# A recurrence in pieces beside its products, and five norms tile by tile, in a two-block transformer kernel

## The chip, the cores and the metric

The kernel runs on one core of a Trainium2 chip. The metric is the device time of one execution in microseconds, taken as the median of several runs. The engines are named as the profile names them: PE (TensorE matmul), PEld (its weight load), DVE (VectorE), ACT (ScalarE), POOL (GpSimd) and SP (SyncE, which here only issues DMAs). A tile of tokens is 128 of the 512 tokens.

## What is computed

A first block and a second block follow each other on 512 tokens of width 1024, all in float32. The parts that matter here are the norms and the recurrent branch of the first block:

```python
def rmsnorm(x, g):
    y = x32 * lax.rsqrt(jnp.mean(jnp.square(x32), axis=-1, keepdims=True) + EPS)
    return y * g

def rg_lru_branch(xr, gr, conv_w, conv_b, w_a, b_a, w_x, b_x, lru_lambda):
    gate = gelu(gr)
    xc = conv_b
    for tap in range(4):                       # causal convolution over time
        xc = xc + xpad[:, tap:tap + S] * conv_w[tap]
    r = sigmoid(einsum('bsne,nef->bsnf', xblk, w_a) + b_a)   # 8 blocks of 128 channels
    i = sigmoid(einsum('bsne,nef->bsnf', xblk, w_x) + b_x)
    log_a = -8.0 * r * softplus(-lru_lambda)
    a = exp(log_a)
    b = sqrt(-expm1(2.0 * log_a)) * (i * xc)
    _, h = associative_scan(combine, (a, b))   # h[t] = a[t] h[t-1] + b[t]
    return h * gate

def first_block(x, ...):
    proj = rmsnorm(x, norm_mix_g) @ w_in       # q, k, v, xr, gr, two gates
    attn_out, rnn_out = diff_attention(q, k, v, ...), rg_lru_branch(xr, gr, ...)
    x = x + (sigmoid(g_attn) * (attn_out @ w_proj_attn) + sigmoid(g_rnn) * (rnn_out @ w_proj_rnn)) @ w_out
    return x + square(relu(rmsnorm(x, norm_mlp_g) @ w_up)) @ w_down
```

The second block has two attentions, a mixture of 32 experts and a gated last stage. Norms over the full width stand ahead of the first block's projections ("mix"), its MLP ("mlp"), the second block's projections ("ln1"), its experts ("ln2") and its last stage ("ple"): five calls.

## The kernel before

**Products.** `Gemm.phase` runs a dense product in pairs of blocks. A block is 1024 x 512 of weights, brought by SP into `weight_ring`; ACT copies each half of it to a rounded high part (L192, `split_high`), DVE takes the rest (L195, `split_low`), and PE makes three products for each piece of weights (L175). `follow` sets the order of ACT and DVE in a phase: split of the next half-blocks, then `drain` of the block that PE has finished, from its PSUM bank to SBUF (L2325 on ACT for banks 0 and 2, L2326 on DVE for banks 1 and 3). A phase is a `nc.Block`: at its end all engines meet, and the next stage begins for all of them together.

**The recurrent branch.** Two pairs of blocks give `xr` (pair 0) and `gr` (pair 1), channels on partitions, both in the buffer `XG`. Then, in a stage of its own, `lru` does the rest. DVE computes the softplus of `lru_lambda` in 18 small instructions of 128x8 (`log1p_steps` is 14 of them), convolves each block of 128 channels (L444 and three of L448), and multiplies the input gate (L441). PE makes the gate products in plain float32 (L479, L481), two a block. ACT makes the GELU of `gr`, then 16 sigmoids (L495), 8 exponentials (L503) and 8 hyperbolic tangents (L507), a square root over the whole buffer (L511). The four-times-larger elementwise steps on DVE (L458, L461, L466, L470) each cover all 4096 columns, and the scan runs in eight instructions (L468). ACT loads a table of functions ahead of each kind.

**The next phase** makes q, k and v. Beside it POOL clears rows of `expert_out` (`clear_expert_rows`: one memset and 31 DMAs), whose landing POOL waits for before the phase can end.

**A norm** (`norm_to_cols`): ACT squares four tiles with a running sum (L316), each waiting for the one before; DVE makes the four means in one instruction (L330), ACT the roots (L320), DVE the reciprocals (L332) and four scalings (L334); then PE transposes 32 pieces, column block by column block (L346), and ACT and DVE write the high and the low part of each of the eight column blocks of `hT` (L323, L338).

`Link` is a helper by which an engine waits for the end of its own last instruction.

## Time and profile before

| | |
|---|---|
| runs | 3301.35, 3324.36, 3324.56 us, median 3324.36 |
| profiled execution, its own time | 3325.41 us |
| its span in the trace | 3323.8 us |
| PE busy | 2884.8 us (87%) |
| DVE busy | 1967.0 us (59%) |
| ACT busy | 1515.1 us (46%) |
| POOL busy | 195.4 us (6%) |
| mean granted clock of TensorE | 0.894 |

The time of the profiled execution is 1.6 us above its span, and 1.05 us above the median of the runs. The granted clock is a share of 2.4 GHz: 1.00 is that level, 0.50 is 1.2 GHz. A busy share is a mean over stages with different limits; the rows below are therefore taken stage by stage.

### The profile page before, as it was taken

The page shows a single profiled execution, that of the slowest core. Times are in us where ns is not written, and L with a number is a line of the kernel's source. Part 1 is how long each engine was busy: PE and PEld are TensorE (multiplying, and loading weights), DVE is VectorE, ACT ScalarE, POOL GpSimd, SP SyncE. Part 2 cuts the span into 40 slices and gives each one's busy share as a digit, 9 for nine tenths or more (in the row PEclk, how much of TensorE's full clock was granted, in tenths as well). Part 3 has the DMA queues.
Part 4 walks back from the last instruction along what each step waited for, and adds up shares of the span by engine and source line. Part 5 has one row for each costly group of instructions (what it writes and reads, how often), then busy time and mean ns, then how long its engine had stood idle before and what let it go on. Part 6 is the DMA issues. An engine that isn't in the chain of part 4 may idle for free. (4 is left out here: it accounts for less than half of the span.)

```text
span 3323.8 us, 35846 instructions
## 1 busy us (share of the span) xinstructions
PE 2884.8 (87%) x12191; PEld 2234.5 (67%) x12191; DVE 1967.0 (59%) x2110; ACT 1515.1 (46%) x1657; POOL 195.4 (6%) x261
## 2 busy tenths in 40 slices
PE   6849689698799997978876399999999999999947
PEld 4538445487678886855556278878887888788725
DVE  2452333413342333266534399999999999999853
ACT  3332222321232222244531277777777777777722
POOL 0020000000000000021100200000000000000020
PEclk9979655699899998978986699999999999999968
DMA  4144000022122223101001499999999999999850
GB/s 161 64 165 157 26 0 0 26 89 89 51 88 90 101 102 97 46 0 52 1 1 43 197 359 372 380 375 363 377 379 366 371 378 378 365 371 381 339 191 26
DMA packets 163254, 616.17 MB, mean 185 GB/s; under 512 B 15407, under 2 KB 32513, under 8 KB 127201
## 3 DMA queue, kind: packets, MB, share of 16 engines
q1 hardware_dynamic: 142328, 549.85, 43.4%
q0 software_dynamic: 15664, 46.41, 3.8%
q10 hardware_dynamic: 5184, 18.88, 1.4%
q8 instruction: 49, 0.80, 0.1%
q14 instruction: 29, 0.23, 0.0%
HBM read 573.60 MB, written 41.45 MB: 185 GB/s over the span
## 5 line engine op out<-in xcount | busy, mean ns | idle before, releaser
L1813 PE MATMUL bank<-unit_high,hT_high 128*128 128x512 f32 x1680 | 674.7, 402 | 8.4 <-DVE hT_low L1909 6.7
L1897 DVE TENSOR_TENSOR unit_low<-weight_ring,unit_high 128x2048 fp32r<-128x2048 f32 x280 | 636.6, 2284 | 73.7 <-ACT unit_high L1971 73.6
L1814 PE MATMUL bank<-unit_low,hT_high 128*128 128x512 f32 x1680 | 664.6, 396 | 0.0
L1815 PE MATMUL bank<-unit_high,hT_low 128*128 128x512 f32 x1680 | 664.5, 396 | 0.0
L1971 ACT ACTIVATE unit_high<-weight_ring 128x2048 fp32r<-128x2048 f32 x280 | 536.4, 1917 | 246.4 <-PE bank L1815 220.7
L195 DVE TENSOR_TENSOR split_low<-weight_ring,split_high 128x2048 fp32r<-128x2048 f32 (+1 forms) x92 | 208.2, 2271 | 652.4 <-ACT split_high L192 652.4
L192 ACT ACTIVATE split_high<-weight_ring 128x2048 fp32r<-128x2048 f32 (+1 forms) x92 | 173.6, 1896 | 687.0 <-PE bank L175 632.4
L1813 PEld LDWEIGHTS bank<-unit_high,hT_high 128*128 128x128 f32 x1680 | 317.2, 189 | 93.2 <-issue 19.1
L1815 PEld LDWEIGHTS bank<-unit_high,hT_low 128*128 128x128 f32 x1680 | 316.9, 189 | 75.3
L1814 PEld LDWEIGHTS bank<-unit_low,hT_high 128*128 128x128 f32 x1680 | 317.6, 189 | 70.7
L1897 DVE TENSOR_TENSOR unit_low<-raw_units,unit_high 128x2048 fp32r<-128x2048 f32 x140 | 317.2, 2286 | 13.7 <-ACT unit_high L1971 13.7
L1971 ACT ACTIVATE unit_high<-raw_units 128x2048 fp32r<-128x2048 f32 x140 | 268.5, 1920 | 93.7 <-PE bank L1815 93.6
L175 PE MATMUL bank<-hT_high,split_high 128*128 128x512 f32 x640 | 254.8, 398 | 26.9 <-DVE split_low L195 26.9
L175 PE MATMUL bank<-hT_low,split_high 128*128 128x512 f32 x640 | 253.7, 396 | 0.0
L175 PE MATMUL bank<-hT_high,split_low 128*128 128x512 f32 x640 | 253.5, 396 | 0.0
L175 PE MATMUL bank<-split_high,hT_high 128*128 128x512 f32 (+1 forms) x320 | 125.0, 391 | 51.2 <-DVE split_low L195 51.2
L175 PEld LDWEIGHTS bank<-hT_high,split_high 128*128 128x128 f32 x640 | 122.5, 191 | 54.9 <-DVE split_low L195 27.9
L175 PEld LDWEIGHTS bank<-hT_low,split_high 128*128 128x128 f32 x640 | 122.5, 191 | 27.1
L175 PEld LDWEIGHTS bank<-hT_high,split_low 128*128 128x128 f32 x640 | 122.2, 191 | 27.1
L175 PE MATMUL bank<-split_high,hT_low 128*128 128x512 f32 (+1 forms) x320 | 124.7, 390 | 0.0
L175 PE MATMUL bank<-split_low,hT_high 128*128 128x512 f32 (+1 forms) x320 | 124.7, 390 | 0.0
L560 DVE TENSOR_REDUCE da_nmax<-bank 128x1 f32<-128x128 f32 (+3 forms) x64 | 31.5, 491 | 144.5 <-PE bank L628 144.5
(463 smaller groups left out, 4019.7 us busy)
## 6 DMA issues: line engine op xcount, KB each, us to landing
weight_ring<-in_w_up SPq DMA_DIRECT2D x226, 1024.0 KB, 6.3
weight_ring<-in_w_down SPq DMA_DIRECT2D x86, 1024.0 KB, 8.8
raw_units<-in_w_up SPq DMA_DIRECT2D x70, 1024.0 KB, 7.9
raw_units<-in_w_down SPq DMA_DIRECT2D x70, 1024.0 KB, 6.5
weight_ring<-in_w_in SPq DMA_DIRECT2D x36, 1024.0 KB, 7.4
expert_out<-expert_rows ACTq DMA_DIRECT2D x36, 512.0 KB, 7.8
expert_out<-blank_rows POOLq DMA_DIRECT2D x31, 512.0 KB, 21.3
weight_ring<-in_w_out SPq DMA_DIRECT2D x8, 1024.0 KB, 7.3
```

Source lines behind the costliest of these rows:

```text
L175: mm = pe.matmul(self.bank[4 * b + j][:, 0:width], lhsT, rhs, start=start and k == 0 and n == 0, stop=stop and k == 7 and n == 2)
L192: eng.activation(self.high[:, h, :, 0:width], raw, ACT.Copy).then_inc(self.high_ready, 1)
L195: eng.tensor_tensor(self.low[:, h, :, 0:width], raw, self.high[:, h, :, 0:width].bitcast(F32), ALU.subtract)\
L560: dve.tensor_reduce(nmax[:, (2 * q + c) % 4:(2 * q + c) % 4 + 1], S[(2 * q + c) % 4][:, 0:nk[q]], AX.X, ALU.max, negate=True).then_inc(s[" ...
L1813: pe.matmul(bk, h[:, k, :], wh, start=first, stop=False)
L1814: pe.matmul(bk, h[:, k, :], wl, start=False, stop=False)
L1815: return pe.matmul(bk, l[:, k, :], wh, start=False, stop=last)
L1897: dve.tensor_tensor(ul[:, u % SPLIT, :], raw[raw_at(i, u)], uh[:, u % SPLIT, :].bitcast(F32), ALU.subtract)\
L1971: act.activation(uh[:, u % SPLIT, :], raw[r], ACT.Copy).then_inc(s["high_ready"], 1)
```

## The change

**Norms.** Each of the five norms now goes tile by tile. ACT squares tile t into one of two buffers and takes the root of tile t-1; DVE makes mean, reciprocal and scaling of a tile before it turns to the next; PE transposes the eight pieces of a tile as soon as that tile is scaled, so its loops are exchanged.

**The recurrent branch.** The function `lru` becomes the class `Lru` with four parts. `load` brings the two gate weights by POOL's queue at the start of the product phase. `exp_of_lambda` (ACT) and `convolve` (DVE) run inside the product phase, just ahead of the drain of block 0 of pair 1; `convolve` holds all eight convolutions and the softplus. `rest` is the stage that follows: exponential, tangent, square and one-minus-square go in four pieces of two channel blocks, then roots, gating and scans in the same pieces; the GELU comes last on ACT. The scan writes `rnnT` itself. The product with the GELU leaves DVE: POOL does it in eight instructions of 128x512 at the start of the q, k, v phase, ahead of the clearing of `expert_out`. `gr` lies in the buffer `diff_out`. The phase is written out instead of looped (`unrolled=True`).

```diff
@@ norm_to_cols
-        sq = st.enter_context(nc.sbuf_tensor(name + "_sq", [P, width], F32))
+        sq = st.enter_context(nc.sbuf_tensor(name + "_sq", [P, 2, width], F32))
...
                 for t in range(TT):
-                    link(act.activation(sq[:, :], x[:, t, width_at:width_at + width], ACT.Square,
-                                        accum_out=stat[:, 0, t:t + 1]))
-
-                act.wait_ge(dve_link, 1)
-                act.activation(stat[:, 2, :], stat[:, 1, :], ACT.Sqrt).then_inc(rooted, 1)
+                    act.activation(sq[:, t % 2, :], x[:, t, width_at:width_at + width], ACT.Square,
+                                   accum_out=stat[:, 0, t:t + 1]).then_inc(act_link, 1)
+                    if t:
+                        act.wait_ge(meaned, t)
+                        act.activation(stat[:, 2, t - 1:t], stat[:, 1, t - 1:t], ACT.Sqrt).then_inc(rooted, 1)
+
+                    act.wait_ge(act_link, t + 1)
+                act.wait_ge(meaned, TT)
+                act.activation(stat[:, 2, TT - 1:TT], stat[:, 1, TT - 1:TT], ACT.Sqrt).then_inc(rooted, 1)
...
-                dve.wait_ge(act_link, TT)
-                link(dve.tensor_scalar(stat[:, 1, :], stat[:, 0, :], 1.0 / width, EPS, ALU.mult, ALU.add))
-                dve.wait_ge(rooted, 1)
-                link(dve.reciprocal(stat[:, 3, :], stat[:, 2, :]))
                 for t in range(TT):
+                    dve.wait_ge(act_link, t + 1)
+                    dve.tensor_scalar(stat[:, 1, t:t + 1], stat[:, 0, t:t + 1], 1.0 / width, EPS, ALU.mult, ALU.add)\
+                       .then_inc(meaned, 1)
+                    dve.wait_ge(rooted, t + 1)
+                    link(dve.reciprocal(stat[:, 3, t:t + 1], stat[:, 2, t:t + 1]))
                     dve.tensor_scalar(rows[:, t, 0:width], x[:, t, width_at:width_at + width], stat[:, 3, t:t + 1],
                                       None, ALU.mult).then_inc(scaled, 1)
...
-                pe.wait_ge(scaled, TT)
-                for j in range(kt):
-                    for t in range(TT):
+                for t in range(TT):
+                    pe.wait_ge(scaled, t + 1)
+                    for j in range(kt):
                         mm = pe.transpose(bank[j % 8][:, t * P:(t + 1) * P], rows[:, t, j * P:(j + 1) * P], ident[:, :])
-                    mm.then_inc(turned, 1)
+                        if t == TT - 1:
+                            mm.then_inc(turned, 1)
@@ class Lru in place of lru()
+    def load(self, pool, w_a_dram, w_x_dram):
+        pool.dma_start(self.wa[:, :, :], w_a_dram.rearrange("n e f -> e n f")).then_inc(self.s["weights"], 16)
+        pool.dma_start(self.wx[:, :, :], w_x_dram.rearrange("n e f -> e n f")).then_inc(self.s["weights"], 16)
+
+    def exp_of_lambda(self, act):
+        act.preload_act_table_set("exp_and_others")
+        act.wait_ge(self.s["abs"], 1)
+        act.activation(self.sp_t[:, 1, :], self.sp_t[:, 0, :], ACT.Exp).then_inc(self.s["exp"], 1)
+
+    def convolve(self, dve):
...
+        for n in range(KT):
+
+            dve.wait_ge(self.gemm.drained[n % 4], 2 * self.gemm.done + n // 4 + 1)
...
+            link(dve.tensor_scalar(xc[:, n, :], xr[:, n, :], w(3),
+                                   vecT[:, VAT["conv_b"] + n:VAT["conv_b"] + n + 1], ALU.mult, ALU.add))
+            for tap in (2, 1, 0):
+                back = 3 - tap
+                last = dve.scalar_tensor_tensor(xc[:, n, back:], xr[:, n, 0:SEQ - back], w(tap),
+                                                xc[:, n, back:], ALU.mult, ALU.add)
+                if tap:
+                    link(last)
+            last.then_inc(s["convolved"], 1)
+        dve.wait_ge(s["exp"], 1)
+        log1p_steps(dve, link, sp_t[:, 2, :], sp_t[:, 1, :], sp_t[:, 3, :], sp_t[:, 4, :])
...
+    def rest(self, r, i):
...
+                for c in range(KT // 2):
+                    for n in (2 * c, 2 * c + 1):
+                        act.activation(a[:, n, :], r[:, n, :], ACT.Exp, scale=sp_t[:, 3, n:n + 1])\
+                           .then_inc(s["decay_ready"], 1)
+                    act.wait_ge(s["decay_ready"], 2 * c + 2)
+                    for n in (2 * c, 2 * c + 1):
+                        act.activation(r[:, n, :], r[:, n, :], ACT.Tanh, scale=sp_t[:, 2, n:n + 1])\
+                           .then_inc(s["tanh_ready"], 1)
+                act.preload_act_table_set("sqrt_and_others")
+                for c, at in enumerate(pieces):
+                    act.wait_ge(s["one_minus"], c + 1)
+                    act.activation(r[:, at, :], r[:, at, :], ACT.Sqrt).then_inc(s["rooted"], 1)
+                act.preload_act_table_set("gelu_apprx_tanh_and_others")
+                act.activation(self.gr[:, :, :], self.gr[:, :, :], ACT.Gelu_apprx_tanh).then_inc(s["gelu"], 1)
...
+                for c, at in enumerate(pieces):
+                    dve.wait_ge(s["rooted"], c + 1)
+                    link(dve.tensor_tensor(i[:, at, :], i[:, at, :], r[:, at, :], ALU.mult))
+                    for n in (2 * c, 2 * c + 1):
+                        dve.tensor_tensor_scan(self.rnnT[:, n, :], a[:, n, :], i[:, n, :], 0.0, ALU.mult, ALU.add)\
+                           .then_inc(s["scanned"], 1)
@@ build
+            def dve_drain(dve, p, b):
+                if p == 1 and b == 0:
+                    recurrence.convolve(dve)
+                by_dve(dve, p, b)
+            gemm.phase(2, recurrent, lambda p: cols_of(hT), act_drain, dve_drain, following=block_pieces(ring, w_in), unrolled=True,
+                       meanwhile=lambda pool: recurrence.load(pool, A["w_rg_a"][0], A["w_rg_x"][0]))
...
             def clear_expert_rows(pool):
+                for n in range(KT):
+                    pool.tensor_tensor(rnnT[:, n, :], rnnT[:, n, :], gr[:, n, :], ALU.mult).then_inc(rnn_gated, 1)
+                pool.wait_ge(rnn_gated, KT)
```

Where the instructions stand, on DVE, at three places. First the end of the recurrent product phase; before, the last split is followed by the drain of pair 1, the meeting of the engines (L236) and the stage's small instructions:

```order
L195 TENSOR_TENSOR split_low<-weight_ring,split_high 128x2048 x2
L2326 COPY XG<-bank 128x512 x4
L236 UNCONDITIONAL_BRANCH
L425 UNCONDITIONAL_BRANCH
L429 TENSOR_SCALAR lru_softplus<-vecT 128x8
L430 TENSOR_TENSOR lru_softplus<-lru_softplus,vecT 128x8
...
L444 TENSOR_SCALAR lru_xc<-XG,vecT 128x512
L448 SCALAR_TENSOR_TENSOR lru_xc<-XG,vecT,lru_xc 128x511
```

The same place after, where `diff_out` is the buffer that holds `gr`:

```order
L195 TENSOR_TENSOR split_low<-weight_ring,split_high 128x2048 x2
L435 TENSOR_SCALAR lru_softplus<-vecT 128x8
L436 TENSOR_TENSOR lru_softplus<-lru_softplus,vecT 128x8
L441 TENSOR_SCALAR lru_xc<-lru_xr,vecT 128x512
L445 SCALAR_TENSOR_TENSOR lru_xc<-lru_xr,vecT,lru_xc 128x511
...
L455 TENSOR_SCALAR lru_softplus<-lru_softplus 128x8
L2335 COPY diff_out<-bank 128x512 x4
L236 UNCONDITIONAL_BRANCH
L501 UNCONDITIONAL_BRANCH
L506 TENSOR_TENSOR lru_i<-lru_i,lru_xc 128x512 x8
```

The convolutions and the softplus have moved ahead of the drain and of the meeting at L236. Second, the end of the recurrent stage; before, from the last gating to the stage's last instruction:

```order
L441 TENSOR_TENSOR lru_i<-lru_i,lru_xc 128x512 x3
L458 TENSOR_TENSOR lru_xc<-XG 128x4096
L461 SCALAR_TENSOR_TENSOR lru_r<-lru_xc,lru_r 128x4096
L466 TENSOR_TENSOR lru_i<-lru_i,lru_r 128x4096
L468 SCALAR_TENSOR_TENSOR lru_xc<-XG,lru_i 128x512 x8
L470 TENSOR_TENSOR rnnT<-lru_xc,XG 128x4096
L419 UNCONDITIONAL_BRANCH
```

The same place after; each pair of lines ahead of a "..." comes four times:

```order
L506 TENSOR_TENSOR lru_i<-lru_i,lru_xc 128x512 x8
L510 TENSOR_TENSOR lru_xc<-lru_xr 128x1024
L512 SCALAR_TENSOR_TENSOR lru_r<-lru_xc,lru_r 128x1024
...
L518 TENSOR_TENSOR lru_i<-lru_i,lru_r 128x1024
L520 SCALAR_TENSOR_TENSOR rnnT<-lru_xr,lru_i 128x512 x2
...
L462 UNCONDITIONAL_BRANCH
```

The wide instructions are in quarters, and the last of them, the product with the GELU, is gone from DVE. Third, a norm ("mix"); before:

```order
L326 UNCONDITIONAL_BRANCH
L330 TENSOR_SCALAR mix_stat<-mix_stat 128x4
L332 RECIPROCAL mix_stat<-mix_stat 128x4
L334 TENSOR_SCALAR mix_rows<-x_rows,mix_stat 128x1024 x4
L338 SCALAR_TENSOR_TENSOR hT_low<-bank,vecT,hT_high 128x512 x8
```

And after, where mean, reciprocal and scaling come four times, once for each tile:

```order
L329 UNCONDITIONAL_BRANCH
L334 TENSOR_SCALAR mix_stat<-mix_stat 128x1
L337 RECIPROCAL mix_stat<-mix_stat 128x1
L338 TENSOR_SCALAR mix_rows<-x_rows,mix_stat 128x1024
...
L342 SCALAR_TENSOR_TENSOR hT_low<-bank,vecT,hT_high 128x512 x8
```

The mean of a tile now stands behind the scaling of the tile before it.

## Rows read from the trace of the kernel before

**Rows 1.** The end of the product phase on DVE: start, us, instruction
```profile
117.27 2.29 DVE L195 TENSOR_TENSOR split_low<-weight_ring,split_high 128x2048 fp32r<-128x2048 f32 x1 [8.86 <-ACT split_high L192]
...
137.58 0.69 DVE L2326 COPY XG<-bank 128x512 f32<-128x512 f32 x1 [4.88 <-PE bank L175]
```

**Rows 2.** The recurrent stage on DVE, in order of time
```profile
140.09 0.17 DVE L352 TENSOR_SCALAR lru_softplus<-lru_softplus 128x8 f32<-128x8 f32 x1 [1.12 <-ACT lru_softplus L488]
...
143.64 0.54 DVE L444 TENSOR_SCALAR lru_xc<-XG,vecT 128x512 f32<-128x512 f32 x1
...
146.45 0.54 DVE L444 TENSOR_SCALAR lru_xc<-XG,vecT 128x512 f32<-128x512 f32 x1
...
196.65 10.03 DVE L468 TENSOR_TENSOR_SCAN lru_xc<-XG,lru_i 128x512 f32<-128x512 f32 x8
206.72 4.42 DVE L470 TENSOR_TENSOR rnnT<-lru_xc,XG 128x4096 f32<-128x4096 f32 x1
```

**Rows 3.** The recurrent stage on ACT, in order of time
```profile
138.56 1.28 ACT L486 ACT_TABLE_LOAD   x1 [3.17 <-PEq L236]
...
150.28 0.69 ACT L495 ACTIVATE lru_i<-bank,vecT 128x512 f32<-128x512 f32 x1 [0.83 <-PE bank L481]
151.14 0.69 ACT L495 ACTIVATE lru_r<-bank,vecT 128x512 f32<-128x512 f32 x1 [0.17 <-PE bank L479]
...
173.93 5.00 ACT L503 ACTIVATE XG<-lru_r,lru_softplus 128x512 f32<-128x512 f32 x8
...
188.54 3.62 ACT L511 ACTIVATE lru_r<-lru_r 128x4096 f32<-128x4096 f32 x1 [3.27 <-DVE lru_r L461]
```

**Rows 4.** The second gate product of the stage on PE
```profile
148.52 1.72 PE L481 MATMUL bank<-lru_xc,lru_wx 128*128 128x512 f32 x2
```

**Rows 5.** Stretches: length, busy us of PE, PEld, DVE, ACT, POOL; clock, DMA
```profile
146.00:150.00 4.00, 3.32 (x4) 1.48 (x5) 3.86 (x7) 0.98 (x2) 0.00 (x0) 0.51 0.00 0
150.00:160.00 10.00, 6.63 (x15) 2.40 (x14) 9.61 (x15) 4.81 (x7) 0.00 (x0) 1.00 0.00 0
```

**Rows 6.** The start of the next phase on DVE and POOL
```profile
211.94 0.95 POOL L2348 MEMSET blank_rows<- 128x1024 f32 x1 [210.24 <-POOLq L92]
...
213.96 2.29 DVE L195 TENSOR_TENSOR split_low<-weight_ring,split_high 128x2048 fp32r<-128x2048 f32 x1 [2.82 <-ACT split_high L192]
```

**Rows 7.** DVE lines of the second attention (ns min/median/max), and a POOL instruction
```profile
L1340 DVE TENSOR_TENSOR nsa_keys_rest<-ident x4: 681/681/682, 1438.7 to 1444.7; 32x512 fp32r<-32x512 f32 x4
...
L1423 DVE TENSOR_TENSOR hT_low<-ident x8: 980/983/985, 1477.8 to 1604.3; 32x512 fp32r<-32x512 f32 x8
...
1477.16 1.06 POOL L992 CAST hT_high<-hT_high 64x512 fp32r<-64x512 f32 x1 [38.78 <-DVE hT_high L1419]
```

**Rows 8.** The clearing of `expert_out`: issues on POOL, and time to landing
```profile
213.21 16.45 POOL L2351 DMA_DIRECT2D expert_out<-blank_rows  x31 [0.32 <-POOL blank_rows L2348]
...
DMA to landing us min/median/max: 3.2/21.3/38.5
```

**Rows 9.** The norm "mlp", in order of time, on ACT, DVE and PE
```profile
903.63 1.06 ACT L316 ACTIVATE mlp_sq<-x_rows 128x1024 f32<-128x1024 f32 x1
...
904.81 0.17 DVE L330 TENSOR_SCALAR mlp_stat<-mlp_stat 128x4 f32<-128x4 f32 x1 [6.29 <-ACT mlp_sq L316]
...
905.60 2.74 DVE L334 TENSOR_SCALAR mlp_rows<-x_rows,mlp_stat 128x1024 f32<-128x1024 f32 x4
908.39 6.67 PE L346 MATMUL bank<-ident,mlp_rows 128*128 128x128 f32 x32 [10.61 <-DVE mlp_rows L334]
909.55 0.69 ACT L323 ACTIVATE hT_high<-bank,vecT 128x512 fp32r<-128x512 f32 x1 [4.27 <-PE bank L346]
```

**Rows 10.** Stretches as in rows 5: a norm's transposes, and the two attentions
```profile
908.00:912.00 4.00, 3.61 (x17) 3.61 (x18) 1.87 (x4) 2.06 (x3) 0.00 (x0) 0.50 0.00 0
...
354.00:640.00 286.00, 219.84 (x592) 126.25 (x592) 109.53 (x253) 81.11 (x190) 0.00 (x0) 0.55 0.00 0
...
1420.00:1680.00 260.00, 211.24 (x939) 139.94 (x940) 159.17 (x461) 127.11 (x351) 48.96 (x62) 0.84 0.05 17
```

More of the change, by code:

```diff
@@ L474, in _ @@
                 pe.wait_ge(s["weights"], 32)
+                pe.wait_ge(s["convolved"], KT)
                 for n in range(KT):
-                    pe.wait_ge(s["convolved"], n + 1)
                     if n >= 4:
                         pe.wait_ge(s["gate_ready"], 2 * (n - 3))
-                    pe.matmul(bank[2 * (n % 4)][:, :], wa[:, n, :], xc[:, n, :], start=True, stop=True)\
+                    pe.matmul(bank[2 * (n % 4)][:, :], self.wa[:, n, :], xc[:, n, :], start=True, stop=True)\
                       .then_inc(s["gate_product"], 1)
-                    pe.matmul(bank[2 * (n % 4) + 1][:, :], wx[:, n, :], xc[:, n, :], start=True, stop=True)\
+                    pe.matmul(bank[2 * (n % 4) + 1][:, :], self.wx[:, n, :], xc[:, n, :], start=True, stop=True)\
                       .then_inc(s["gate_product"], 1)
@@ L506, in _ @@
-                for n in range(KT):
-                    act.activation(r[:, n, :], r[:, n, :], ACT.Tanh, scale=sp_t[:, 2, n:n + 1])\
-                       .then_inc(s["tanh_ready"], 1)
-                act.preload_act_table_set("sqrt_and_others")
-                act.wait_ge(s["one_minus"], 1)
-                act.activation(r[:, :, :], r[:, :, :], ACT.Sqrt).then_inc(s["rooted"], 1)
-    sem.over()
+                for c in range(KT // 2):
[6 more added lines that the diff above has]
+                           .then_inc(s["tanh_ready"], 1)
@@ L2328, in build, with tb, act_drain @@
             x[:, j, b * 512:(b + 1) * 512], bk[:, :], x[:, j, b * 512:(b + 1) * 512], ALU.add))
+        O = first.enter_context(nc.sbuf_tensor("diff_out", [P, TT, D], F32))
+        gr = O[:, :, :].rearrange("p t d -> p (t d)").rearrange("p (k s) -> p k s", k=KT)
         with ExitStack() as st:
-            XG = st.enter_context(nc.sbuf_tensor("XG", [P, 2, KT, SEQ], F32))
-            gemm.phase(2, recurrent, cols_of(hT), *copies(lambda p, b, j: XG[:, p, 4 * b + j, :]),
-                       following=block_pieces(ring, w_in))
-            lru(nc, sem, bank, vecT, XG, A["w_rg_a"][0], A["w_rg_x"][0], rnnT)
-        O = first.enter_context(nc.sbuf_tensor("diff_out", [P, TT, D], F32))
+            def tb(name, shape):
+                return st.enter_context(nc.sbuf_tensor(name, shape, F32))
+            xr, xc, wa, wx = tb("lru_xr", [P, KT, SEQ]), tb("lru_xc", [P, KT, SEQ]), tb("lru_wa", [P, KT, P]), tb("lru_wx", [P, KT, P])
+            recurrence = Lru(nc, bank, vecT, gemm, xr, gr, xc, wa, wx, tb("lru_softplus", [P, 8, KT]), rnnT)
+            by_act, by_dve = copies(lambda p, b, j: (xr, gr)[p][:, 4 * b + j, :])
+            def act_drain(act, p, b):
+                if p == 1 and b == 0:
+                    recurrence.exp_of_lambda(act)
+                by_act(act, p, b)
+            def dve_drain(dve, p, b):
+                if p == 1 and b == 0:
+                    recurrence.convolve(dve)
+                by_dve(dve, p, b)
+            gemm.phase(2, recurrent, lambda p: cols_of(hT), act_drain, dve_drain, following=block_pieces(ring, w_in), unrolled=True,
+                       meanwhile=lambda pool: recurrence.load(pool, A["w_rg_a"][0], A["w_rg_x"][0]))
+            recurrence.rest(tb("lru_r", [P, KT, SEQ]), tb("lru_i", [P, KT, SEQ]))
+            recurrence.sem.over()
         with ExitStack() as st:
```

111 lines of the change are left out of this document (39 added, 72 removed).

## The prediction, made before the changed kernel was run

> **What bounds the kernel now.** PE is busy for 87% of the span, but the change touches stretches where it is not the limit, so I read the trace by stage: the stretches first, then each stage of the change in order of time with what each engine waits for.
>
> The product phase ends when PE's last bank is drained at 137.58 + 0.69 = 138.27 us [rows 1]. DVE is nearly idle for its last 18 us: the last split ends at 117.27 + 2.29 = 119.56. The recurrent stage then runs to 206.72 + 4.42 = 211.14 [rows 2]. In it no engine is full. DVE leads first (18 small instructions from 140.09 to 143.64, then eight convolutions at 146.45 - 143.64 = 2.81 each, with the gating between them), then ACT (exponentials and tangents from 173.93), then the two hand wide instructions to each other: the root of 3.62 starts at 188.54 and DVE sits through it, and 10.03 of scans and a product of 4.42 end the stage [rows 2, 3]. A norm is a chain as well: squares, mean, root, reciprocal, four scalings, and only then PE [rows 9]. The 1360 us of the experts hold none of this.
>
> **The change part by part.** All times are on the clock of the profiled execution.
>
> *Recurrence, end of the phase.* From 119.56 DVE now does: two small instructions (0.4, at the 0.2 each that 18 in 3.55 give), eight convolutions (8 x 2.81 = 22.5), the rest of the softplus (3.55), and four copies of PSUM (4 x 0.69 = 2.8), 29.2 in all [rows 1, 2]. The phase thus ends at 148.8, 10.5 later than now, by DVE and no longer by PE. What is queued behind the convolutions on DVE is the drain of `gr`'s banks 1 and 3; PE has no further block that wants those banks, so nobody waits for it but the end of the phase. ACT's table load and small exponential sit in its idle time ahead of drains that nobody waits for. POOL's two loads of gate weights have over 70 us to land.
>
> *Recurrence, the stage.* It starts 138.56 - 138.27 = 0.29 after the phase, at 149.1 [rows 1, 3]. PE has then been idle for some 11 us. In the kernel before, the first two products after an idle time ran at a granted clock of 0.51, which is the lower level, with 1.72 us a product, and from 150 us on the clock was 1.00 [rows 4, 5]. I take the same again: 0.15 + 2 x 1.72 puts the second sigmoid at 152.7, fourteen more follow at 151.14 - 150.28 = 0.86, the pitch at which ACT and warm products keep step, and the last ends at 152.7 + 12.0 + 0.7 = 165.4 [rows 3, 4]. Table load 1.28: 166.7. Sixteen exponentials and tangents at 5.00 for eight, and four short waits between (0.1 each, estimated): 177.1. Table load: 178.4. First root, a quarter of 3.62 and 0.1 for the start: 179.4. Then DVE closes the stage: four times a product of a quarter of 4.42 (1.2 with its start) and two scans of 10.03 / 8 = 1.25, 3.7 each, 14.8: the stage ends at 194.3, against 211.14 [rows 2, 3]. **Gain 16.8 us.** Beside it lie: the gating on DVE (beside the sigmoids), the quarters of square and one-minus-square (2.4 a piece on DVE beside 2.6 on ACT; uncovered, the last piece alone would cost 2.4), and table load and GELU (1.28 + 3.62) on ACT behind the last root, ending near 187.5, 7 us before the scans do. Were there a third product at the lower clock, the gain would be 0.9 less; I take 16.0 to 17.5.
>
> *The product with the GELU on POOL.* The trace has no two-input POOL instruction. One with one input and the same 512 columns takes 1.06 [rows 7]; I bound the new ones by 0.6 and 2.1 and take 1.2, near that row, so eight take 10 us. What they move back is the clearing of `expert_out`: issued from 213.21 for 16.45, landed by 229.7 + 38.5 = 268 at the latest [rows 8], in a phase that runs to 353. It has 85 us to spare. On the path is something else: DVE's first split comes 2.0 us after POOL's start [rows 6], while POOL multiplies. The row for such a meeting: the same addition of two inputs takes 681 ns at L1340 and 980 ns at L1423, where a POOL cast is under way, 0.3 longer [rows 7]. So I take 0.5 us of delay for the first split, between 0 and one POOL instruction (2.1). The second split has ten microseconds of PE's work as its cover.
>
> The Trainium skill, page "SBUF — State Buffer", section "Who interferes with whom", states that a VectorE instruction with two inputs in SBUF and a GpSimd instruction that reads SBUF exclude each other for a whole instruction, and the second one waits. The trace agrees by the 0.3 us above. The page "GPSIMD Engine Reference", section "Performance versus the Vector engine", gives 4497 ns for an addition of 2048 columns; a quarter, 1.1 us, is an estimate for one of the eight, and by it the delay would be 0 to 1.1 instead of 0 to 2.1.
>
> *Five norms.* Take "mlp" [rows 9]. Squares come at 904.81 - 903.63 = 1.18, so the first square is done at 901.27. From a mean's start to its scaling's start, over ACT and back, are 905.60 - 904.81 = 0.79. The first root stands behind the second square (902.45), so the first scaling starts near 903.0. The mean of tile 1 waits on DVE behind that scaling (0.7): from here DVE's loop is the slowest, 0.79 + 0.7 = 1.5 a tile against 1.4 for a square and a root. The last scaling starts at 907.5 and ends at 908.2, hardly before PE's start at 908.39 now. What is won is that only the last tile's transposes are left: before, ACT's first evacuation comes 909.55 - 908.39 = 1.16 after PE's start, for four transposes; now one will do, about 0.5, so 908.7, a gain of 0.8. But the transposes ran at a granted clock of 0.50 [rows 10], 6.67 / 32 = 0.21 each: four tiles of 1.7 from 903.8 on are slower than DVE's loop, and the first transpose of the last tile is done only at 909.3, a gain of 0.3. After that ACT's eight evacuations set the pace as before. Five norms give 1.5 to 4; the row I have is at the lower clock, so I take **2 us**, near the lower end. Below, I allow a loss of 1, since each norm gets nine more small instructions with their waits.
>
> **Sum.** -16.8 - 2.0 + 0.5 = -18.3. The profiled execution, 3325.41, would become 3307.1; it lies 1.05 above the median of the runs, so the forecast is **3306 us**, 0.55% faster. Bounds of the terms: -16.0 - (-1) + 2.1 = -12.9 and -17.5 - 4 = -21.5, so 3303 to 3311.
>
> **The rivals.**
>
> *The clock of the attentions falls otherwise, faster.* One of the three runs before took 3301.35, 23 us less than the others, so the same program has a faster course. The profile shows where there is room: the first attention was granted 0.55 with PE busy for 220 of 286 us, the second 0.84 [rows 10]; both now start some 17 us earlier. If the changed kernel's usual course is the faster one, 3306 - 23 = 3283. For it: one in three runs. Against it: nothing in the change alters what PE does there. Chance 0.17.
>
> *The same, slower than before.* The second attention has PE busy for 211 of 260 us at 0.84 [rows 10]. If it were granted less, its 211 x 0.84 = 177 us of full-speed work would take longer; from a mean of 177 / (211 + 18.3) = 0.77 down the whole gain is gone. At 0.70 it is 253 us, 42 more: 3348. The first attention shows that 0.55 occurs. Against it: none of four executions before was that slow. Chance 0.06, a third of it beyond 1%.
>
> *The gate products stay at the lower clock.* PE is idle longer ahead of them. All sixteen at 1.72 take 27.5 instead of 3.4 + 12.0: 12 us of the gain go, 3318. Against it: in the stage before the clock was 1.00 from 150 us on with PE busy for two thirds [rows 5], and now it is fuller. Chance 0.10.
>
> *The convolutions do not fit beside the products.* If they ran slower beside PE's work, the end of the phase would move: at 5.1 instead of 2.81 each nothing is left. Against it: DVE's copies in that phase take 0.69 like other 512-column instructions. 3315 to 3325, chance 0.04.
>
> **How the numbers follow.** The forecast has 0.63. The bound of 1%, about what a measurement of this kernel can tell from no change, lies at 3291 and 3358. Below 3291 is nearly all of the first rival: 0.16. Above 3358 a third of the second: 0.02. The rest, 0.82, is within 1%. The range of 8 in 10 must hold the forecast with its bounds, the third rival (3318) and part of the first, whose own time is 3283: 3280 to 3321.
>
> **What would show it.** Right, if in the changed profile DVE goes from the last split straight through eight convolutions of 2.8 and ends the phase 10 to 11 us after PE's last product; if the stage lasts about 45 us instead of 73; if the last scans run back to back with no wait for a root; if POOL's eight products end well ahead of the phase; and if ACT's first evacuation in each norm comes about 0.3 to 0.8 earlier after the first square. Wrong, if the gate products come at 1.72 throughout, if a split of the next phase waits for POOL by more than one instruction, or if the attentions or the experts, which the change does not touch, differ by more than the sum itself.

## The result, and the profile after

The changed kernel takes 3300.22 us in the median of 12 runs (3261.5 to 3306.06), the kernel before 3321.53 in 12 runs beside them. The ratio is 0.9928, with a 95% interval of 0.99 to 0.9956: faster by 0.7%, within the 1% of the kernel before to which the prediction gave 0.82, and 5.8 us below the forecast of 3306. The profiled execution took 3300.27 us with a span of 3298.7, against 3325.41 and 3323.8, so the span is 25.1 us shorter. I split that by landmarks: the stretch from the end of DVE's last split of the recurrent product phase to ACT's first split for q, k and v, and for each norm the stretch from ACT's table load to ACT's first instruction of the next stage.

| us | before | after | norms alone | recurrence alone |
|---|---|---|---|---|
| recurrent stretch | 92.46 | 75.02 | 92.47 | 75.10 |
| five norms | 90.22 | 80.37 | 80.27 | 90.01 |
| first attention | 265.4 | 265.3 | 265.1 | 247.9 |
| MLP | 355.3 | 356.3 | 356.4 | 355.3 |
| between the norms "ln1" and "ln2" | 468.8 | 471.7 | 471.5 | 468.8 |
| experts | 1447.5 | 1445.4 | 1445.4 | 1447.5 |

So -17.44 from the recurrence, -9.85 from the norms and +0.44 at the start of the q, k, v phase; all else adds +1.7.

The recurrence of the changed kernel on DVE, and where it meets the next phase (start, us, instruction; the same places as [rows 1, 2, 6]):

```profile
116.00 2.29 DVE L195 TENSOR_TENSOR split_low<-weight_ring,split_high 128x2048 fp32r<-128x2048 f32 x1 [8.86 <-ACT split_high L192]
...
118.49 0.55 DVE L441 TENSOR_SCALAR lru_xc<-lru_xr,vecT 128x512 f32<-128x512 f32 x1
...
138.78 2.32 DVE L445 SCALAR_TENSOR_TENSOR lru_xc<-lru_xr,vecT,lru_xc 128x511 f32<-128x511 f32 x3
...
144.56 2.48 DVE L2335 COPY diff_out<-bank 128x512 f32<-128x512 f32 x4
...
178.38 1.23 DVE L518 TENSOR_TENSOR lru_i<-lru_i,lru_r 128x1024 f32<-128x1024 f32 x1 [1.07 <-ACT lru_r L497]
...
190.11 2.34 DVE L520 TENSOR_TENSOR_SCAN rnnT<-lru_xr,lru_i 128x512 f32<-128x512 f32 x2
195.25 6.02 DVE L195 TENSOR_TENSOR split_low<-weight_ring,split_high 128x2048 fp32r<-128x2048 f32 x2 [2.80 <-ACT split_high L192]
```

From 118.29 DVE goes without a gap through eight convolutions of 2.82, the softplus and four copies to 147.04. From 178.38 to 192.45 it goes through multiplications and scans without waiting for a root; the gap of 3.27 of [rows 3] is gone. The two splits of the next phase, 4.50 together before, take 6.02, since POOL multiplies then. ACT, PE and POOL of the same stretch (the same places as [rows 3, 4, 6]):

```profile
147.33 1.28 ACT L477 ACT_TABLE_LOAD   x1 [13.22 <-PEq L236]
...
151.30 0.69 ACT L481 ACTIVATE lru_i<-bank,vecT 128x512 f32<-128x512 f32 x1 [1.02 <-PE bank L472]
...
163.50 0.69 ACT L481 ACTIVATE lru_i<-bank,vecT 128x512 f32<-128x512 f32 x1 [0.17 <-PE bank L472]
...
193.31 3.71 ACT L192 ACTIVATE split_high<-weight_ring 128x2048 fp32r<-128x2048 f32 x2 [7.20 <-PEq L92]
```

```profile
147.51 2.04 PE L470 MATMUL bank<-lru_xc,lru_wa 128*128 128x512 f32 x2 [11.25 <-PEq L236]
149.35 1.92 PE L472 MATMUL bank<-lru_xc,lru_wx 128*128 128x512 f32 x2
151.06 1.25 PE L470 MATMUL bank<-lru_xc,lru_wa 128*128 128x512 f32 x2
...
198.04 0.79 PE L175 MATMUL bank<-split_high,hT_high 128*128 128x512 f32 x1 [34.58 <-DVE split_low L195]
```

```profile
193.34 14.07 POOL L2374 TENSOR_TENSOR rnnT<-rnnT,diff_out 128x512 f32<-128x512 f32 x8 [150.24 <-POOLq L92]
```

The norm "mlp", on ACT, PE and DVE (the same place as [rows 9]):

```profile
879.99 1.28 ACT L313 ACT_TABLE_LOAD   x1 [20.76 <-PEq L236]
...
884.75 5.66 PE L350 MATMUL bank<-ident,mlp_rows 128*128 128x128 f32 x32 [5.77 <-DVE mlp_rows L338]
887.85 0.75 DVE L338 TENSOR_SCALAR mlp_rows<-x_rows,mlp_stat 128x1024 f32<-128x1024 f32 x1
889.68 4.73 ACT L326 ACTIVATE hT_high<-bank,vecT 128x512 fp32r<-128x512 f32 x8 [2.06 <-PE bank L350]
890.40 5.36 DVE L342 SCALAR_TENSOR_TENSOR hT_low<-bank,vecT,hT_high 128x512 fp32r<-128x512 f32 x8 [1.80 <-ACT hT_high L326]
896.12 1.91 ACT L192 ACTIVATE split_high<-weight_ring 128x2048 fp32r<-128x2048 f32 x1 [1.70 <-PEq L305]
```

The same writing of `hT` in the kernel before, where the table load stood at 898.79:

```profile
910.40 0.69 ACT L323 ACTIVATE hT_high<-bank,vecT 128x512 fp32r<-128x512 f32 x1 [0.17 <-PE bank L346]
...
910.27 6.53 DVE L338 SCALAR_TENSOR_TENSOR hT_low<-bank,vecT,hT_high 128x512 fp32r<-128x512 f32 x8 [1.93 <-ACT hT_high L323]
```

The first evacuation, ACT's first copy of a column block out of PSUM, comes 889.68 - 879.99 = 9.69 after the table load, against 10.76. And the eight follow faster: before, the second to the seventh each waited 0.17 for PE, whose four transposes a column block take 0.85 at the lower clock; now nothing separates them on ACT (0.6 each), and DVE's eight take 5.36 instead of 6.53. 1.07 + 1.17 = 2.24 is this norm's gain (18.36 to 16.13).

Stretches of the changed kernel (length, busy us of PE, PEld, DVE, ACT, POOL; clock, DMA), the last one the first attention from table load to table load; then the kernel before:

```profile
147.40:151.00 3.60, 3.49 (x4) 1.51 (x5) 0.00 (x0) 1.90 (x2) 0.00 (x0) 0.50 0.00 0
151.00:164.00 13.00, 12.46 (x29) 5.29 (x27) 4.85 (x7) 10.12 (x15) 0.00 (x0) 0.98 0.00 0
900.40:908.40 8.00, 8.00 (x24) 6.37 (x25) 2.15 (x1) 0.00 (x0) 0.00 (x0) 0.66 0.60 199
336.37:601.68 265.31, 214.77 (x560) 121.40 (x560) 97.07 (x244) 72.14 (x182) 0.00 (x0) 0.55 0.00 0
```

```profile
354.40:619.75 265.35, 214.67 (x560) 121.22 (x560) 97.04 (x244) 72.28 (x182) 0.00 (x0) 0.55 0.00 0
921.44:929.44 8.00, 8.00 (x28) 6.50 (x29) 2.15 (x1) 0.00 (x0) 0.00 (x0) 0.79 0.57 203
```

Both profiled executions had the first attention at the same clock, so their spans compare fairly. The 8 us at the start of the MLP's products show one price of the new norm: its transposes end earlier ahead of the products, so PE idles 10.0 us there instead of 6.37, and the clock of those 8 us is 0.66 instead of 0.79. That is 8 x 0.13 = 1.0 us of full-speed work, the MLP's +1.0.

### The profile page after: what moved, and what is told of

Its sections match the earlier page's. It is cut to its first block and busy times, and to the rows that moved or that the text cites. A ratio compares the mean times of both kernels' runs of the same rounds, so it can differ in the third digit from the quotient of the medians.

```text
span 3298.7 us, 35886 instructions
## 1 busy us (share of the span) xinstructions
PE 2886.3 (87%) x12191; PEld 2237.9 (68%) x12191; DVE 1967.5 (60%) x2148; ACT 1514.5 (46%) x1675; POOL 209.3 (6%) x271
## 5 line engine op out<-in xcount | busy, mean ns | idle before, releaser
L1822 PEld LDWEIGHTS bank<-unit_high,hT_high 128*128 128x128 f32 x1680 | 318.1, 189 | 90.0 <-issue 16.8
```

The costliest lines, as they stand in the source:

```text
L1822: pe.matmul(bk, h[:, k, :], wh, start=first, stop=False)
```

## The experiments

**The two halves of the change.** The norms alone are the kernel before with the changed `norm_to_cols`; the recurrence alone is the changed kernel with the old one.

```diff
@@ norms_only, against before (and reversed for recurrence_only, against the changed kernel)
-                pe.wait_ge(scaled, TT)
-                for j in range(kt):
-                    for t in range(TT):
+                for t in range(TT):
+                    pe.wait_ge(scaled, t + 1)
+                    for j in range(kt):
...
```

> The kernel before with the five norms tile by tile, the recurrent branch as before. By the trace after, a norm (from ACT's table load to ACT's first instruction of the next stage) takes 15.9 to 16.3 us against 17.8 to 18.4, 9.9 us for the five. If the two halves of the change are independent, this kernel gains 9 to 11 us against before, with the recurrent stretch (end of DVE's last split to ACT's first split of the next phase) at 92.5 as before. The forecast's own term for the norms, 2 us, would leave each at 17.5 to 18.

> The changed kernel with the norms of before. If the halves are independent: recurrent stretch 75.0 us as in the changed kernel (92.5 before), the norms at 17.8 to 18.4, and 16 to 18 us less than before over the whole. Rival: part of the norms' gain comes from what the recurrence left in the clock or in the queues; then the norms are shorter than before here too.

Measured: norms 3314.4 us (10 runs), ratio 0.9976 [0.9949, 1.0003]; recurrence 3298.22 (10 runs), ratio 0.9951 [0.9924, 0.9977]. The table above has their stages. The medians are 9.1 and 25.3 below the kernel before on that chip (3323.49 in 22 runs); the interval of the norms holds 1, so what the norms give is read from the stretches and not from the runs. Each half moves its own stretch by the same amount as in the whole change, so they do not touch each other. The +1.0 of the MLP, the +2.7 between "ln1" and "ln2" and the -2.1 of the experts come with the norms and not with the recurrence. The 25.3 is more than the 16 to 18 expected; the execution that was profiled of the recurrence alone had a shorter first attention:

```profile
336.75:584.66 247.91, 193.73 (x560) 110.43 (x560) 96.86 (x244) 72.15 (x182) 0.00 (x0) 0.62 0.00 0
```

**Which part of the recurrence pays.** All eight convolutions go back into the stage, each gate product waiting for its own; or six stay in the phase, as many as end before PE's last product, and two and the softplus go into the stage.

```diff
@@ none_in_phase (0) and six_in_phase (6), against the changed kernel
-        for n in range(KT):
+        for n in range(6):
             dve.wait_ge(self.gemm.drained[n % 4], 2 * self.gemm.done + n // 4 + 1)
...
@@ rest
-                pe.wait_ge(s["convolved"], KT)
                 for n in range(KT):
+                    pe.wait_ge(s["convolved"], n + 1)
...
+                for n in range(6, KT):
+                    self.block(dve, link, n)
+                self.softplus(dve, link)
```

> The changed kernel with all eight convolutions and the softplus back in the stage, ahead of the gating, while PE takes each block as soon as it is convolved; only the two smallest instructions stay in the product phase. Theory 1: putting all eight beside the products buys nothing by itself, since it pushes the end of the phase back by 10.5 us while in the stage the convolutions run beside gate products and sigmoids: the last sigmoid ends within 2 us of where it does now, and the recurrent stretch is 74 to 78 us against 75.0. Theory 2: hiding 22.5 us of convolutions under the products is the main gain: the stretch goes back to 85 us or more.

> The changed kernel with six convolutions in the product phase, as many as DVE's idle time before PE's last product holds (18.7 us for 0.4 + 6 x 2.81 = 17.3), and two with the softplus in the stage, beside the first gate products. Theory 1: the phase ends with PE again, about 9 us earlier, and PE finds six blocks ready: the recurrent stretch falls from 75.0 to 65 to 68 us. Theory 2 (what is hidden counts, and two fewer are hidden): the stretch grows by up to 2 x 2.81 + 3.55 = 9 us.

Measured: with none in the phase the stretch is 74.85, with all eight 75.02, with six 63.85, less than the 65 to 68 expected. The ratios to before are 0.9921 [0.9889, 0.9952] in 7 runs and 0.9879 [0.981, 0.9948] in 4. The medians, 3284.47 and 3287.74, do not show the difference of the stretches, since they mix executions: the first attention took 241 us in the profiled execution without convolutions in the phase and 263 in the one with six. Among runs whose mean granted clock lies between 0.895 and 0.898, the first kernel took 3299.59 to 3303.84 and the second 3286.76 to 3289.15.

Moving all eight beside the products bought nothing. It takes 22.5 us out of the stage but lets the phase end 10 us later, leaves PE idle for 11.25 ahead of sixteen gate products, and has these end no sooner: with none in the phase, the sigmoids keep nearly up with DVE's convolutions. That kernel on DVE, and its last sigmoid on ACT, 44.8 after the last split (45.9 in the changed kernel):

```profile
137.06 0.69 DVE L2349 COPY diff_out<-bank 128x512 f32<-128x512 f32 x1 [4.91 <-PE bank L175]
138.42 0.55 DVE L440 TENSOR_SCALAR lru_xc<-lru_xr,vecT 128x512 f32<-128x512 f32 x1 [0.67 <-DVEq L236]
...
163.09 0.69 ACT L491 ACTIVATE lru_i<-bank,vecT 128x512 f32<-128x512 f32 x1 [0.17 <-PE bank L482]
```

The same run shows a gain that the prediction did not name. In the kernel before, too, all eight convolutions stand in the stage, but there the last sigmoid ends 53.1 after the last split. On DVE a multiplication of the input gate between two convolutions and the two behind the last one, and on ACT that sigmoid:

```profile
152.08 0.68 DVE L441 TENSOR_TENSOR lru_i<-lru_i,lru_xc 128x512 f32<-128x512 f32 x1
...
169.77 1.41 DVE L441 TENSOR_TENSOR lru_i<-lru_i,lru_xc 128x512 f32<-128x512 f32 x2
...
171.93 0.69 ACT L495 ACTIVATE lru_i<-bank,vecT 128x512 f32<-128x512 f32 x1 [0.17 <-PE bank L481]
```

The convolutions began there 24.1 after the last split, behind the softplus, and ended at 50.2, with five multiplications of 0.72 between them. With none in the phase they begin at 19.5, ahead of the softplus, and end at 42.0 with nothing between them. That order gives 4.6 + 3.6 = 8.2 us, which is what the last sigmoid gains.

With six, the phase ends at 137.84, 19.6 after the last split where the kernel before took 18.7, and the gate products start at the higher clock; PE's first ones, and the stretch around them:

```profile
138.31 1.10 PE L480 MATMUL bank<-lru_xc,lru_wa 128*128 128x512 f32 x2 [1.96 <-PEq L236]
139.24 1.02 PE L482 MATMUL bank<-lru_xc,lru_wx 128*128 128x512 f32 x2
```

```profile
138.10:141.00 2.90, 2.69 (x7) 1.29 (x8) 2.73 (x5) 2.66 (x3) 0.00 (x0) 1.00 0.00 0
```

Of its 11.2 us, 9.2 are the earlier end of the phase (19.6 after the last split instead of 28.75: two convolutions and the softplus, 2 x 2.82 + 3.54) and 2.0 the start at the higher clock.

**The order and the statistics of the norm, apart.** The first keeps the tile-by-tile statistics and lets PE go by columns again; the second keeps one mean for four tiles and has PE go by tiles.

```diff
@@ column_order, against the changed kernel (one_mean_tile_order: the reverse, against before)
-                for t in range(TT):
-                    pe.wait_ge(scaled, t + 1)
-                    for j in range(kt):
+                pe.wait_ge(scaled, TT)
+                for j in range(kt):
+                    for t in range(TT):
...
```

> The changed kernel with the transposes of each norm in the old order, column block by column block, so that PE starts only when all four tiles are scaled; mean, root and scaling stay tile by tile. Theory 1 (the norms gain mostly because PE's transposes no longer pace the evacuations): the eight evacuations of ACT go back from 0.6 to the 0.85 us pitch of four transposes, and a norm takes 17 to 17.5 us, against 15.9 to 16.3 changed and 17.8 to 18.4 before. Theory 2 (the statistics by tile are the gain, the order of the transposes is not): 15.9 to 16.5, as in the changed kernel.

> The kernel before with only PE's two loops exchanged in each norm: a tile is transposed as soon as it is scaled, but means, roots and reciprocals are made for all four tiles together as before. Theory 1, sharpened: the order helps only when PE starts early; here PE starts 7.6 us after the table load instead of 9.6 and needs some 5.5 to 6.7 us to the last tile's first transpose, so ACT's evacuations start 1 to 2 us later than before but run at 0.6: a norm of 17.5 to 18.7 us, about as before. Rival (the halves simply add): 1.2 us less than before, 16.6 to 17.2.

Measured in one profiled execution each: the five norms take 84.28 with the statistics alone (-5.94 against before) and 96.28 with the order alone (+6.06); with both -9.85. Neither part explains the whole, and the order by itself loses. PE and ACT of the norm "mlp", first the columns (table load at 863.38), then the tiles with one mean (901.55):

```profile
872.04 5.46 PE L350 MATMUL bank<-ident,mlp_rows 128*128 128x128 f32 x32 [9.67 <-DVE mlp_rows L338]
873.19 0.69 ACT L326 ACTIVATE hT_high<-bank,vecT 128x512 fp32r<-128x512 f32 x1 [2.19 <-PE bank L350]
874.05 0.69 ACT L326 ACTIVATE hT_high<-bank,vecT 128x512 fp32r<-128x512 f32 x1 [0.17 <-PE bank L350]
...
875.75 3.00 ACT L326 ACTIVATE hT_high<-bank,vecT 128x512 fp32r<-128x512 f32 x5 [0.17 <-PE bank L350]
```

```profile
909.16 5.99 PE L346 MATMUL bank<-ident,mlp_rows 128*128 128x128 f32 x32 [8.63 <-DVE mlp_rows L334]
914.42 4.74 ACT L323 ACTIVATE hT_high<-bank,vecT 128x512 fp32r<-128x512 f32 x8 [6.39 <-PE bank L346]
```

By columns the first evacuation comes 9.81 after the table load and three stand at PE's pitch of 0.85 before the clock rises (0.50 up to 875, 0.86 in the 2.5 us behind). By tiles with one mean the eight take 4.74, but the first must wait for 24 transposes of other tiles and comes at 12.87. Only where the first tiles' transposes lie beside the later tiles' statistics are both had: 9.69 and 4.73. The start of the MLP tells the same two apart: by columns PE idles 7.00 ahead of it, the clock of its first 8 us is 0.70 and the MLP takes 356.0; by tiles with one mean PE idles 9.99, the clock is 0.64 and the MLP takes 356.4, though this norm is the longest of all. So that price goes with the idle time ahead of the products and not with a short norm.

**The product with the GELU.** Once on DVE at the end of the stage, once on POOL behind the 31 DMAs of the clearing.

```diff
@@ gelu_product_on_dve (in rest), against the changed kernel; POOL's loop goes
+                dve.wait_ge(s["scanned"], KT)
+                dve.wait_ge(s["gelu"], 1)
+                dve.tensor_tensor(self.rnnT[:, :, :], self.rnnT[:, :, :], self.gr[:, :, :], ALU.mult).then_inc(s["input_gated"], 1)
@@ pool_products_late (in clear_expert_rows): POOL's loop stands here
+                for n in range(KT):
+                    pool.tensor_tensor(rnnT[:, n, :], rnnT[:, n, :], gr[:, n, :], ALU.mult).then_inc(rnn_gated, 1)
+                pool.wait_ge(rnn_gated, KT)
                 pool.wait_ge(blank_written, 16 * (ITEMS - SEQ * TOPK // P))
```

> The changed kernel with the product of scan and GELU as one DVE instruction at the end of the recurrent stage, and none on POOL. If taking it off DVE is worth its length less the meeting on SBUF: the recurrent stretch is 79.4 us (75.0 + 4.4), and PE's first product of the next phase comes 4.3 us after the phase's start instead of 4.7, 4.0 us lost in all. Rival (DVE has room there, as the GELU ends 6 us ahead of the scans): less than 2 us lost.

> The changed kernel with POOL's eight products behind the clearing of the rows of the expert output, instead of ahead of it. If the two first splits of the next phase on DVE (6.0 us for two, 4.5 before) wait for POOL's reads: 4.5 again, and PE's first product 4.3 us after the start of the phase instead of 4.7. Rival (the lengthening is from the new place of the buffers or from something else at the phase's start): 6.0 and 4.7 stay.

Measured in one profiled execution each: on DVE the stretch is 79.78, 4.8 longer than 75.02, and the pair of splits is back at 4.49. Late on POOL the stretch is 75.38, the pair 4.49 and the first product comes 4.29 after the phase's start, as before. So the +0.44 at the phase's start is the meeting of POOL and DVE. The late placement only moves that meeting, though. POOL, DVE and PE of that kernel:

```profile
211.05 10.04 POOL L2378 TENSOR_TENSOR rnnT<-rnnT,diff_out 128x512 f32<-128x512 f32 x8
213.66 9.58 DVE L195 TENSOR_TENSOR split_low<-weight_ring,split_high 128x2048 fp32r<-128x2048 f32 x1 [13.74 <-ACT split_high L192]
224.80 2.29 DVE L195 TENSOR_TENSOR split_low<-weight_ring,split_high 128x2048 fp32r<-128x2048 f32 x1 [1.56 <-ACT split_high L192]
236.74 2.29 DVE L195 TENSOR_TENSOR split_low<-weight_ring,split_high 128x2048 fp32r<-128x2048 f32 x1 [8.46 <-ACT split_high L192]
...
223.29 0.50 PE L175 MATMUL bank<-split_high,hT_high 128*128 128x512 f32 x1 [0.48 <-DVE split_low L195]
```

The third split takes 9.58 instead of 2.29 and ends 2.15 after POOL's last product; PE waits 0.48 for it, and a later split comes 11.94 after its predecessor where 11.20 is the pitch of the others. The q, k, v phase takes 143.6, against 143.1 in the changed kernel and 142.5 without any product in it. In its second profile the changed kernel takes 142.6, where the kernel before takes 142.4: there only 0.2 of the 0.44 is left at the end of the phase.

**Six convolutions in the phase, and the products late.** Both edits together, with the changed kernel run again on the same chip.

> The version that the runs so far point to: six convolutions in the product phase, two with the softplus in the stage, and POOL's products behind the clearing of the expert rows. Expected by its parts: recurrent stretch 63.9 us, PE's first product of the next phase 4.3 us after its start, norms 80.3 us for five: 11.6 us less than the changed kernel and some 38 less than before, a ratio to before near 0.989, where the executions share the same granted clock in the first attention. If the two edits collide (POOL's products now later, beside later splits), the stretch of the q, k, v phase grows by more than 1 us instead.

> The changed kernel itself, beside the version above on the same chip, to see its executions and the length of its first attention once more. If the two courses of the runs are those of the first attention: its times again lie in two groups 17 to 25 us apart, with the mean granted clock near 0.895 in the one and above 0.90 in the other; the ratio to before is 0.990 to 0.9956. If the courses were the change's own, before would not show them on this chip.

Measured: 3291.28 us (7 runs), ratio to before 0.9905 [0.987, 0.994]; the changed kernel again 3297.93 (12 runs), 0.9921 [0.9895, 0.9946]. The stretch is 63.88, as with six alone, and the first product comes at 4.29. The q, k, v phase is 143.7 long, with a split of 9.29 in it, and 143.6 with six alone: the 0.44 was given back inside the phase. The medians differ by 6.6, less than the 11.2 of the stretches (75.10 in the changed kernel's second profile); the profiled execution had the longest first attention of all, 267.97. The runs of the changed kernel lie in two groups, 3274.60 to 3285.54 and 3296.47 to 3304.02, and those of the kernel before as well.

**The product on DVE beside the next phase's products.** With six convolutions in the phase, DVE multiplies behind its first drain of q, k and v, where it waits for ACT anyway. The phase is written out instead of looped for this.

```diff
@@ six_and_beside, against six_in_phase; POOL's loop goes
+            def drain_and_gate(dve, p, b):
+                by_dve(dve, p, b)
+                if p == 0 and b == 0:
+                    dve.tensor_tensor(rnnT[:, :, :], rnnT[:, :, :], gr[:, :, :], ALU.mult).then_inc(rnn_gated, 1)
```

> Six convolutions in the product phase as before, and the product with the GELU (one DVE instruction of 4.42 us) behind DVE's first drain in the q, k, v phase, no longer on POOL. Where the products stood late on POOL, the third split of that phase took 9.3 to 9.6 us instead of 2.29 and the phase lasted 143.6 to 143.7; with no product in the phase at all it lasted 142.5. Theory A (POOL's run of products holds DVE's split, and that is the phase's loss): first product at 4.29, the pair of splits 4.49, every other split 2.29, the product lies in DVE's idle 8.9 us between the fourth and the fifth split, and the phase lasts 142.4 to 142.6; the recurrent stretch stays at 63.9. Theory B (the longer phase comes with the earlier start of the stage or with the clock at its start, not with POOL): the splits are as in A but the phase still lasts 143.4 to 143.7. Theory C (DVE's product delays the fifth split): that split starts later than 42.4 to 42.7 us into the phase and the phase is 143 or more. Against the changed kernel A gives 11.2 + 0.4 to 0.6 us, so 3286 to 3289 where the first attention is granted 0.55, and less where it is granted more.

Measured: 3280.25 us (6 runs), ratio 0.9889 [0.9857, 0.9921], the lowest median of the kernels with four runs or more; the kernel before took 3314.41 (11 runs) on that chip, and six alone has a ratio no worse, 0.9879, so the two are not told apart. The phase takes 142.3 and all splits behind the first pair 2.29, as theory A had it (142.4 to 142.6). DVE, and PE at the start of the recurrent stage:

```profile
215.52 2.29 DVE L195 TENSOR_TENSOR split_low<-weight_ring,split_high 128x2048 fp32r<-128x2048 f32 x1 [8.87 <-ACT split_high L192]
...
218.93 4.42 DVE L2397 TENSOR_TENSOR rnnT<-rnnT,diff_out 128x4096 f32<-128x4096 f32 x1
226.67 2.29 DVE L195 TENSOR_TENSOR split_low<-weight_ring,split_high 128x2048 fp32r<-128x2048 f32 x1 [3.33 <-ACT split_high L192]
...
138.72 1.66 PE L480 MATMUL bank<-lru_xc,lru_wa 128*128 128x512 f32 x2 [2.08 <-PEq L236]
```

The same place in the kernel with six and late products:

```profile
137.89 1.10 PE L480 MATMUL bank<-lru_xc,lru_wa 128*128 128x512 f32 x2 [2.08 <-PEq L236]
```

The product lies wholly in idle time. Its pitch of splits is 11.15 throughout; since the changed kernel itself shows 11.20 in one execution and 11.15 in another, only 0.4 to 0.7 of the 1.3 us between the two phases (143.6 and 142.3) is the meeting, and the rest stands in six alone too, where no split was held (143.6). The expected 63.9 of the stretch came out at 65.58: here PE's first gate products ran at the lower clock after 2.08 idle (1.66 for the first two, clock 0.60 from 138.5 to 141.5), where with six alone they ran at the higher one after 1.96. The length of the idle time alone does not decide it: with six and late products it was 2.08 as well, and the first two took 1.10.

## Why the prediction was right, and where it was not

**Right: the recurrence.** The phase was to end 29.2 after DVE's last split; it did at 28.75. The last sigmoid was to end 45.8 after that split; it did at 45.9, with two gate products at 1.84 and 1.71, a third between, and the rest at 0.86. Exponentials and tangents took 10.5 for 10.4. The closing four pieces took 14.07 for 14.8, and so the term is -17.4 for -16.8, within its bounds. What the sum hid is that it priced the new path as a whole: the run with none in the phase shows that the convolutions' new place gave none of it over leaving them in the stage in the new order. Up to the last sigmoid the gain is 7.2 (53.1 to 45.9); the order of convolutions, softplus and gating alone gives 8.2 there. From the last sigmoid to the end of the stage 38.5 became 28.3. The product with the GELU off DVE is 4.5 of these 10.3, by the run that puts it back; the other 5.8 are left for the pieces, which let scans follow roots. No run has the pieces alone, so their share is a difference and not measured.

**Right: POOL and DVE.** +0.5 predicted, 0.44 measured, and the reason tested by moving POOL's products. A POOL product takes 10.04 / 8 = 1.26 where DVE does not hold it (1.2 taken), and 1.76 in the mean at the phase's start. The Trainium skill, page "SBUF — State Buffer", section "Who interferes with whom", has the pair exclude each other for a whole instruction; the traces agree in that 4.50 becomes 6.02 and returns to 4.49. The late run goes further than one instruction: the split waited some 7.3 us, to the end of POOL's run.

**Wrong in size: the norms.** Predicted -2.0, with bounds of -1.5 to -4; measured -9.85. The step that failed is "After that ACT's eight evacuations set the pace as before". They did not set it before: PE's transposes did, 0.85 a column block at the lower clock against 0.6 that ACT needs, as the 0.17 of waiting in six of the eight evacuations says. I had the 0.21 of a transpose and used it for the first evacuation only. The other part, the first evacuation, gained 1.07 instead of 0.3 to 0.8: DVE's loop ran at 1.3 a tile and not 1.5, and the clock rose during the transposes (0.65 over them, 0.50 before). Over the five norms the first evacuation came 1.0 to 1.5 earlier.

**The number.** The profiled execution is 6.8 below its forecast of 3307.1: 7.9 more from the norms and 0.6 more from the recurrence, less 1.7 that the sum did not have. The median of 3300.22 lies outside the sum's own bounds, 3303 to 3311; that the range of 3280 to 3321 holds it is owed to the room left for the clock rival, not to the term of the norms.

**The rivals.** That gate products stay at the lower clock is refuted by the stretch of 0.98. That the convolutions run slower beside products is refuted by 2.82 each. The two clock rivals named the right place: the first attention lasts 265 us at 0.55, 248 at 0.62 and 241 at 0.65 with the same 560 PE instructions, as here with no convolution in the phase.

```profile
336.30:577.55 241.25, 186.78 (x560) 107.49 (x560) 96.82 (x244) 72.11 (x182) 0.00 (x0) 0.65 0.00 0
```

But executions of one kernel differ so: the changed kernel had 265.31 and, run again, 247.97. So the change alone does not choose it, and its runs spread over it as those of before do.

**Open.** Of what the norms gave back, the MLP's +1.0 is accounted for by the clock of its first products. The +2.8 between "ln1" and "ln2" lies in the second attention and behind it, where PE's same instructions take longer at a slightly lower clock. The second attention, before and after:

```profile
1448.66:1695.38 246.72, 203.45 (x911) 131.34 (x910) 144.63 (x440) 125.33 (x347) 33.12 (x39) 0.87 0.05 18
```

```profile
1426.49:1675.04 248.55, 205.88 (x911) 132.31 (x910) 144.91 (x440) 125.16 (x347) 33.41 (x39) 0.86 0.05 18
```

The stretch behind it goes from 63.87 at 0.87 to 64.98 at 0.85. Every profile with the early statistics and the order by tiles has +2.7 to +2.9 here, the columns +5.1 and one mean +0.2. So it goes with the early statistics, and in a small way the slower clock rival came true there, but no run shows what lowers the clock. The -2.1 of the experts is not explained. What sets the clock of the first attention was not tried.

## What to carry to other kernels

Work moved beside another engine's work is free only up to the end of that work: count what fits (here six convolutions of eight), since the two that did not fit, with the softplus, cost the whole gain of the other six. Take a control that keeps the new order but not the new place, or the order's gain (8.2 here) is credited to the place. In a loop of producer and consumer, read each gap's releaser before saying who sets the pace: here a wait of only 0.17 for PE, row after row, was the sign that PE set it. Two edits can pay only together (order +6.06, statistics -5.94, both -9.85), and an instruction that is moved off a meeting should be followed to the next one.

## What was not expected of the hardware

A DVE split that came 2.6 us into a run of eight POOL products lasted 9.58 us (9.29 in a second kernel) and ended only behind the run, while at the phase's start the same engines took turns (6.02 for two splits, 14.07 for eight products). After the same 2.08 us of idle time PE's first two gate products took 1.10 us, at the higher clock, in one kernel and 1.66, at the lower one, in another. And the granted clock of one stage, with the same instructions, was 0.55 in one execution of the changed kernel and 0.62 in another, 17 us of the whole.
